# Casting six experts of layer 0 to bf16 during the convolution, with the convolution four chunks behind its projection

## The diff under test

Three edits. The convolution follows four chunks behind the projection instead of two, with four buffers for a chunk's products; zeroing of part of the experts' output goes to ScalarE's queue. The cast list begins with experts 4, 6, 8, 10, 12 and 14 of layer 0: three casts after each of chunks 2 to 7; these experts' weights then come as bf16 by SyncE's queue. The first norms are issued one tile ahead of the products.

```diff
+PRE0 = (4, 6, 8, 10, 12, 14)
-        casts = [(l, e, j) for l in (1,) for e in range(NE) for j in range(3)]
+        casts = [(l, e, j) for l in range(2) for e in (range(NE) if l else PRE0) for j in range(3)]
...
-                gp = sb("gp", [128, 3, 4, TT], BF16, p2)
+                gp = sb("gp", [128, 4, 4, TT], BF16, p2)
...
                 def zero(n):
-                        S.dma('sp', ysd[j * 128:(j + 1) * 128, :].rearrange("p (a n) -> p a n", n=512),
+                        S.dma('act', ysd[j * 128:(j + 1) * 128, :].rearrange("p (a n) -> p a n", n=512),
...
+                def rms0(tt):
+                    rms_tile(tt, 'g_mix', 0, lambda k: xn(k, tt * TT, TT))
+
+                rms0(0)
                 for tt in range(NTT):
-                    rms_tile(tt, 'g_mix', 0, lambda k, t1=tt: xn(k, t1 * TT, TT))
+                    if tt + 1 < NTT:
+                        rms0(tt + 1)
                     for c in range(2):
                         pw1(c, tt)
...
-                for c in range(2, NC8 + 2):
+                for c in range(2, NC8 + 4):
                     if c < NC8:
                         for tt in range(NTT):
                             pw1(c, tt)
                         regroup(c)
                         zero(4)
-                    if c - 1 < NC8:
-                        build(c - 1)
-                    conv(c - 2)
+                        for _ in range(3):
+                            if len(casts) > NE * 3:
+                                pump(1)
+                    if 3 < c < NC8 + 3:
+                        build(c - 3)
+                    if c >= 4:
+                        conv(c - 4)
...
                 def load_w(e):
                     for j in range(3):
-                        if l:
+                        if l or e in PRE0:
                             S.dma('sp', ring[e % NBR][:, j * NIN:(j + 1) * NIN], w16[l][e, :, j * NIN:(j + 1) * NIN],
```

More of the change, by code:

```diff
@@ L634, in pw1 @@
                     S.act(sg[:, tt % 2, :], pg[:], AF.Sigmoid, bias=P('b_pw1', 8 + c))
-                    S.stt(gp[:, c % 3, :, tt * 128:(tt + 1) * 128].rearrange("p i u -> p u i"),
+                    S.stt(gp[:, c % 4, :, tt * 128:(tt + 1) * 128].rearrange("p i u -> p u i"),
                           pa[:].rearrange("p (u i) -> p u i", i=4), P('b_pw1', c),
@@ L639, in regroup @@
                 def regroup(c):
-                    S.dma('sp', gpd[c], gp[:, c % 3], outs=[("gpd", 0, 1, c, c + 1)])
+                    S.dma('sp', gpd[c], gp[:, c % 4], outs=[("gpd", 0, 1, c, c + 1)])
                     for i in range(4):
```

## What the kernel has to compute

```python
for i in range(2):                                   # layer 0: convolution, layer 1: block-sparse attention
    xn = rms_norm(h, g_mix[i])
    mix = conformer_conv(...) if i == 0 else moba_attention(...)
    h = h + mix
    h = h + hier_moe(rms_norm(h, g_ffn[i]), ...)     # 16 experts, hidden 512, two per token
    h = h + sigmoid(rms_norm(h, g_ple[i]) @ ple_w_gate[i]) * (p[i] @ ple_w_proj[i])

def conformer_conv(xn, ...):
    a, g = split(xn @ w_pw1 + b_pw1)                 # 1024 -> 2 x 1024
    u = a * sigmoid(g)
    u = depthwise_causal_conv(u, width=31) + b_dw
    u = silu(layer_norm(u, ln_g, ln_b))              # over the 1024 channels
    return u @ w_pw2 + b_pw2

def hier_moe(xf, ...):
    ...
    for e in range(16):
        hdn = silu(xf @ w_gate[e]) * (xf @ w_up[e])
        y = y + combine[:, e:e + 1] * (hdn @ w_down[e])
```

## Baseline

| | |
|---|---|
| time, median of 3 runs | 2704.12 us (2691.53 to 2707.1) |
| profiled execution, its time / its span | 2705.48 us / 2704.4 us |
| TensorE, VectorE, ScalarE, GpSimd busy | 68%, 37%, 31%, 17% of the span |
| TensorE / DMA shares of the chain that ended last | 47% / 20% |
| DMA queues issued by GpSimd | 197.78 MB, 43.3% of 16 engines |
| DMA queues issued by the other engines | 150.79 MB, 16.6% |

### Profiler output for the unedited kernel

One profiled execution on the slowest core, in us unless ns is written; L12 is line 12 of the kernel. 1 busy time (PEld: TensorE's weight loads), 2 busy tenths in 40 slices (PEclk: granted clock), 3 DMA queues, 4 the chain that ended last, 5 costly groups with the idle time before them and its releaser, 6 DMA issues.

```text
span 2704.4 us, 34699 instructions; the slowest of 8 cores (2668.4 to 2704.4 us)
## 1 busy us (share of the span) xinstructions
PE 1828.9 (68%) x11056; PEld 1009.2 (37%) x11056; DVE 1001.2 (37%) x1996; ACT 825.5 (31%) x1322; POOL 467.3 (17%) x542
## 2 busy tenths in 40 slices
PE   4799076328766665365777788877973399975567
PEld 1244032114433333222245565656421255543223
DVE  3565644522221111434543333333345332323443
ACT  3334411102111111234545555555311122222322
POOL 0000401132111121331300000000011411123233
PEclk8799588659887777577899999989986599996778
DMA  6254462129999999420156777695920299998231
GB/s 175 48 161 111 121 112 46 44 63 185 197 197 188 180 172 178 157 78 16 33 69 84 100 101 102 96 109 89 165 98 16 75 281 286 292 301 240 95 115 63
DMA packets 100599, 354.15 MB, mean 131 GB/s; under 512 B 13344, under 2 KB 25632, under 8 KB 81968
## 3 DMA queue, kind: packets, MB, share of 16 engines
q0 software_dynamic: 45472, 197.78, 43.3%
q1 hardware_dynamic: 52080, 150.79, 16.6%
q10 hardware_dynamic: 2848, 3.15, 0.5%
HBM read 393.61 MB, written 137.95 MB: 197 GB/s over the span
## 4 chain that ended last, share of the span: by engine, by line
PE 47%; DMA 20%; DVE 12%; issue 8%; ACT 8%; another core or an unknown queue 3%; POOL 1%; DVEq 1%; ACTq 0%; SPq 0%; POOLq 0%
PE ps L261 42%; DMA xt<-xnd,xi 10%; DMA ysd<-ysb 5%; PE ps L265 4%; ACT sq L278 2%; DVE gb L299 2%; DMA xt<-xnd,xs 2%; DVE xgC L299 1%; DVE xnb L299 1%; DMA gpd<-gc 1%; DVE q L299 1%; ACT pt L278 1%; ACT L278 1%; ACT gb L278 1%
## 5 line engine op out<-in xcount | busy, mean ns | idle before, releaser
L261 PE MATMUL ps<-xTT,ring 128*128 128x384 bf16 (+1 forms) x2304 | 363.6, 319 | 36.1 <-DVE ysb L305 27.7
L261 PEld LDWEIGHTS ps<-xTT,ring 128*128 128x128 bf16 x2304 | 217.0, 99 | 181.9 <-issue 51.2
L261 PE MATMUL ps<-xgA,w 128*128 128x512 bf16 x768 | 192.2, 406 | 88.2 <-DMA xgA<-gpd 70.2
L265 PE MATMUL ps<-idb,xt 128*128 128x128 bf16 x800 | 72.6, 257 | 216.8 <-DMA xt<-xnd,xi 190.9
L278 ACT ACTIVATE pt<-ps,cst_s 128x512 bf16<-128x512 f32 (+1 forms) x288 | 180.4, 659 | 91.3 <-PE ps L261 84.0
L261 PE MATMUL ps<-ring,hdn 128*128 128x512 bf16 x800 | 200.1, 410 | 0.8 <-DVE hdn L281 0.8
L261 PE MATMUL ps<-xgD,wh 128*128 128x512 bf16 x512 | 139.1, 421 | 82.5 <-DVE q L299 55.0
L261 PE MATMUL ps<-sq,ones_bf 128*128 128x512 bf16 x256 | 112.1, 443 | 109.2 <-ACT sq L278 90.9
L265 PE MATMUL ps<-cst_s,gb 128*128 128x128 f32 x256 | 59.4, 409 | 168.2 <-DVE gb L299 151.9
L261 PE MATMUL ps<-xgC,ring 128*128 128x512 bf16 x512 | 164.5, 474 | 4.6 <-DVE xgC L299 3.6
L278 ACT ACTIVATE sq<-h 128x512 bf16<-128x512 f32 x192 | 113.4, 624 | 172.0 <-PE ps L261 122.2
(11 more groups left out here) (210 smaller groups left out, 2755.9 us busy)
## 6 DMA issues: line engine op xcount, KB each, us to landing
ring<-w_moe POOLq DMA_DIRECT2D x48, 1024.0 KB
ysd<-ysb SPq DMA_DIRECT2D x96, 512.0 KB
w<-w_moe POOLq DMA_DIRECT2D x48, 1024.0 KB
ring<-w SPq DMA_DIRECT2D x48, 1024.0 KB
ysd<-zt SPq DMA_DIRECT2D x19, 512.0 KB
xnd<-xrow SPq DMA_DIRECT2D x32, 256.0 KB
yT<-h SPq DMA_DIRECT2D x32, 256.0 KB
h<-xP SPq DMA_DIRECT2D x14, 512.0 KB
```

The lines of the kernel that those rows point to most:

```text
L261: return self.op('pe', lambda e: e.matmul(out, lhsT=lhsT, rhs=rhs, start=start, stop=stop, **kw), ins=[lhsT, rhs], outs=[out], inc=inc)
L265: return self.op('pe', lambda e: e.transpose(out, in_, ident), ins=[in_, ident], outs=[out])
```

## Measured

Run time went up by 2.4%.

The changed kernel takes 2766.57 us (median of 4 runs, 2758.22 to 2775.04) against 2705.61 us of the kernel before beside it: a ratio of 1.0237, with a 95% interval of 1.0183 to 1.029. It is slower by 2.4%, where 1.2% faster was forecast.

A forecast was written before the change was run, and what follows sets the result against it. It took TensorE's waits to bound the first norms, TensorE the projection's loop and DMA layer 0's experts. 2704 + 39 (norm late) - 67 (experts) = 2676 us, said as 2672 for fewer loads before gathered tokens; range 2632 to 2710 us.

The forecast's parts named there:

- 126 us of casts and 71 us of the rest: Projection's loop: sixteen casts (126 us) and the other DMA (71 us) end at about 311 us.
- the delay of the convolution: Projection's loop: TensorE could be delayed at no cost, as GpSimd's subtractions of the later norm stand behind the casts.
- 39 us late: Norm after the convolution: starts at about 311 us instead of 272, behind the casts; 39 us lost.
- 7.5 from the casts under the attention: Casts in the projection's loop: 7.5 us per MB, from 0.711 of 600 us for 56.90 MB; about 7.9 us each.
- The predicted wait for GpSimd: Norm after the convolution: GpSimd issues the casts, waits for the one two back, and its subtractions stand behind them.
- the 24 us: First norms: one tile ahead, about 24 us of TensorE's waits go; the loop begins at about 100 us, not 124.
- gain 67 us: Experts of layer 0, bound by DMA: six experts at 11.2 us less each (29.9 against 18.7 us) give 67 us.
- its strongest risk: Casts and convolution's small transfers slow each other; last casts land at 350 us or later, norm loses 80: 2718 us; 0.13 slower.

## Looking back

### Why the prediction was wrong

**The main cause.** The change made the kernel 2.4% slower because the casts and the convolution's regrouping (the trip of each chunk's products through DRAM) ran at the same time on the same DMA engines, and there the regrouping lost. The queues moved about one packet for one, although the casts' packets were by far the longest: in one stretch the casts' queue moved 765 packets, ScalarE's zeroing of the experts' output 765 and SyncE's regrouping 649, at 86.7%, 6.6% and 7.7% of the engines' time. From 102 to 318 us, while the DMA engines were full, it was 2879 packets of the casts' queue and 2880 of the regrouping's. These are the changed kernel's rows from 195 to 255 us (queue, packets, MB, share):

```profile
q0 software_dynamic: 765, 5.58, 86.7%
q1 hardware_dynamic: 649, 0.99, 7.7%
q10 hardware_dynamic: 765, 1.50, 6.6%
```

A short packet of the regrouping so waited about the time of a cast's packet, 1.09 us (0.867 x 60 us x 16 / 765), and a chunk's write landed in 18 to 46 us instead of 3 to 8 us. TensorE, which needs these products, worked 59.5 of 216 us until the casts were done. The norm behind the convolution started at 411 us instead of 273 on one core, 138 us late, and the experts gave back about 61. The casts reached it in two ways. With the zeroing put back on SyncE's queue the norm started at 358 us with casts and at 243 us without: 115 us by way of that queue, which then carries the regrouping and, ahead of it, the zeroing (2.1 of the 2.80 MB in its longest wait). The zeroing on ScalarE's queue held that engine and added 53 us (411 instead of 358). Together that is 168 us, of which the earlier start of the loop gave back 30. Making the casts' packets short (0.57 KB instead of 7.2), with the same bytes and the zeroing on SyncE, started the norm at 273 to 296 us on the eight cores instead of 350 to 359, and the ratio to the old kernel went from 1.0134 (1.0047 to 1.0222) to 1.002 (0.9982 to 1.0058).

The Trainium skill, "DMA: Bandwidth & Descriptors", section "Queues, rings and completion order", says that each DMA engine goes round-robin between the queues it has work for, a packet at a time. The trace of the kernel with the zeroing on SyncE agrees where the casts' packets were long: 1518 packets against 1503 in 110 us. Where they were short it does not count one for one: 3319 against 1235 in 19.5 us. So what the profile counts as a packet may not be the unit of a turn.

**The step that failed.** The prediction added the DMA work of the loop, 126 us of casts and 71 us of the rest, as if the queues shared time in any order, and took the delay of the convolution to be free, because the norm would wait for GpSimd, busy with casts until 311 us, anyway. The norm would so start 39 us late; it started 138 us late. The end of the casts came out about right, the last was issued at 292 us, but partly by luck: the casts' queue took 180 us of the engines for 19.92 MB from 102 to 318 us, 9.0 us per MB where the prediction took 7.5 from the casts under the attention, and 23 us of DMA work (0.25 of 93 us) was still to come. The order was wrong. The casts kept the engines while the regrouping, on which the convolution depends and behind it the rest of the loop, got 0.99 of 8.07 MB in the 60 us shown; when the casts ended, 93 us of TensorE's work was still to do. The norm came after that and not after the casts: GpSimd waited 104 us for TensorE. The predicted wait for GpSimd did appear once the casts' packets were short: the norm's sums were ready at 280.5 us and GpSimd's first subtraction began at 321.3 us.

**A part that was not counted.** Moving the zeroing to ScalarE's queue was taken as free. ScalarE stood 21.3, 37.1, 43.5 and 14.8 us in its issues, and with it the sigmoids and the copies of the convolution's results out of PSUM. With the zeroing back on SyncE the norm started at 358 instead of 411 us (53 us). Without any casts the same move cost 32 us: the norm started at 274.9 us with the zeroing on ScalarE, at 242.9 us with it on SyncE, and the ratios to the old kernel were 1.0007 and 0.9898, the second 1.0% faster. Semaphores of its own for each zeroing transfer did not free ScalarE (three groups of issues of 30, 70 and 66 us), so the hold does not need a shared semaphore.

**What was right.** The first norms one tile ahead were forecast to start the projection's loop at 100 us instead of 124, and it starts at about 98; with them and the convolution four chunks behind, and nothing else changed, the norm after the convolution started 30 us earlier on six of the eight cores. But the 24 us were to come from TensorE's waits, and there the number is partly luck. Until the loop TensorE waited 44.6 us before (31.0 for squares, 13.6 for normed tiles) and 35.8 us after, about 9 us less. The rest came with the granted clock, in the mean 0.79 before and 0.93 after: 208 matmuls took 73.58 us, 0.354 us each, and 221 took 61.96 us, 0.280 us each, which is 15 us for 208 (the columns below are TensorE, weight loads, VectorE, ScalarE, GpSimd, clock, DMA share, GB/s; first before, then after):

```profile
0.00:124.00 124.00, 73.58 (x208) 22.05 (x208) 50.26 (x64) 40.86 (x58) 4.52 (x13) 0.79 0.44 109
```

```profile
0.00:98.00 98.00, 61.96 (x221) 22.94 (x222) 52.71 (x65) 38.21 (x57) 4.50 (x13) 0.93 0.59 150
```

The experts were forecast to gain 67 us; from the first to the last store they took 372 instead of 432 us on the slowest cores, about 61 us less, and 63 us less in the mean of the eight cores. 138 lost at the norm and 61 gained at the experts make 77; the two profiled spans, of different cores, differ by 70 us (2774.0 and 2704.4).

**The other side.** The prediction named small transfers and casts slowing each other as its strongest risk, at 2718 us and a chance of 0.13. That the two slow each other was right, but not the way to the norm: there the casts were to land late, at 350 us or after, and the norm to lose 80 us behind them. The last cast was issued at 292 us, and the norm lost 138 us behind the starved convolution and the held ScalarE.

**Open.** No run kept the long casts and took the zeroing out of the loop, so what the regrouping alone would have lost is not shown. The short packets also changed the order in which the casts walk DRAM; whether the order alone did a part is not shown. Whether the greater distance alone gains anything was not tried apart from the first norms. What in a queue makes an issue wait is not shown, only that it needs no shared semaphore.

### What to carry to other kernels

Before bulk DMA is laid under a stage, look not only at the stage's DMA share but at whether that stage depends on small transfers, and count the packets per engine that have to get through, those ahead of them in their queue too, times the time of one bulk packet: that is a first estimate of their new latency, somewhat low (1503 / 16 x 1.07 = 101 us here, in a stretch of 110 us). Idle DMA time is free only where nothing on the chain has to get through it; otherwise put the bulk transfers elsewhere, or make their packets short (here that only brought the time back to that of the kernel before). Bulk writes on the queue of an engine that has arithmetic on the chain cost here 32 us without casts and 53 us with them.

### What was not expected of the hardware

- Two queues that both had work got the same number of packets, 1518 and 1503, although one held 92.5% of the engines' time: with long packets a queue got the larger share. With short ones it was 3319 and 1235.
- An issue on ScalarE's queue held the engine for up to 69.7 us per group of four, with no semaphore of an earlier transfer to wait for. The first group of four took 3.9 us.
- Contiguous pieces of 512 elements went out in packets of 7.26 KB as those of 2048 did; only an order in which neighbours don't follow each other made them short, 0.57 KB. Short packets were no dearer per MB (8.4 us of the engines against 9.3); the casts' rate fell from 100 to 82 MB per ms as the other queue got its share.
